# Six of fourteen odd projections moved beside the threshold search

**Profiler page.** How to read it: one execution, slowest core, us unless ns; L and a number is a source line. 1 busy time by engine, 2 the same in 40 slices (tenths; PEclk the granted TensorE clock), 3 DMA queues, 4 the chain that set the end, 5 groups by cost and what they waited for, 6 DMA issues and landing times. The chain is left out here.

```text
span 3388.4 us, 48637 instructions
## 1 busy us (share of the span) xinstructions
PE 2974.6 (88%) x19603; PEld 2704.0 (80%) x19603; DVE 1630.0 (48%) x3018; ACT 841.6 (25%) x1559; POOL 264.5 (8%) x279
## 2 busy tenths in 40 slices
PE   8999799968899999999996996028799999999996
PEld 8998466638799999999995983015499999999995
DVE  2111288747464344333455127988265433443445
ACT  2110167632432000000013112655333000000003
POOL 2000100005000000000000631014100000000000
PEclk9999899985799999999997997559899999999998
DMA  6323310031211111111101431000111111111101
GB/s 233 103 88 109 117 51 2 1 138 49 85 43 63 38 38 39 50 44 56 38 13 36 129 106 43 0 0 4 57 66 50 38 63 38 38 51 38 63 13 52
DMA packets 63287, 193.63 MB, mean 57 GB/s; under 512 B 7812, under 2 KB 32292, under 8 KB 53792
## 3 DMA queue, kind: packets, MB, share of 16 engines
q1 hardware_dynamic: 58176, 172.86, 14.6%
q0 software_dynamic: 3904, 12.46, 1.2%
q10 hardware_dynamic: 1008, 5.41, 0.4%
HBM read 159.68 MB, written 35.36 MB: 58 GB/s over the span
## 5 line engine op out<-in xcount | busy, mean ns | idle before, releaser
L163 PE MATMUL f_up<-f_x_high,f_w_first 128*128 128x352 f32 x1056 | 347.6, 329 | 22.0 <-issue 22.0
L163 PE MATMUL f_up<-f_x_high,f_w_second 128*128 128x352 f32 x1056 | 344.7, 326 | 0.0
L165 PE MATMUL f_up<-f_x_high,f_w_first 128*128 128x352 f32 x1056 | 344.2, 326 | 0.0
L165 PE MATMUL f_up<-f_x_high,f_w_second 128*128 128x352 f32 x1056 | 342.7, 325 | 0.0
L164 PE MATMUL f_up<-f_x_low,f_w_first 128*128 128x352 f32 x1056 | 341.8, 324 | 0.0
L164 PE MATMUL f_up<-f_x_low,f_w_second 128*128 128x352 f32 x1056 | 340.3, 322 | 0.0
L163 PE MATMUL f_down<-f_h_high,f_w_high 128*128 128x352 f32 x960 | 313.4, 326 | 13.9 <-issue 8.7
L165 PE MATMUL f_down<-f_h_high,f_w_low 128*128 128x352 f32 x960 | 309.6, 323 | 0.0
L164 PE MATMUL f_down<-f_h_low,f_w_high 128*128 128x352 f32 x960 | 309.6, 323 | 0.0
L864 DVE TENSOR_TENSOR f_gated<-f_silu,f_up 128x352 f32<-128x352 f32 x108 | 56.2, 521 | 513.5 <-PE f_up L165 513.5
L878 DVE TENSOR_TENSOR xT_sb<-xT_sb,f_down 128x352 f32<-128x352 f32 x384 | 198.4, 520 | 160.9 <-PE f_down L165 160.9
(11 more groups left out here) (479 smaller groups left out, 5885.0 us busy)
## 6 DMA issues: line engine op xcount, KB each, us to landing
f_raw<-w SPq DMA_DIRECT2D x44, 1024.0 KB, 4.8
f_raw__2<-w SPq DMA_DIRECT2D x22, 1024.0 KB, 6.8
pe<-pe_y SPq DMA_DIRECT2D x27, 528.0 KB, 2.9
pe_raw<-w_in_e SPq DMA_DIRECT2D x27, 512.0 KB, 4.0
po<-po_y SPq DMA_DIRECT2D x14, 528.0 KB, 2.9
po_raw<-w_in_o SPq DMA_DIRECT2D x14, 512.0 KB, 4.2
xT_sb<-xT ACTq DMA_DIRECT2D x4, 1056.0 KB, 11.2
ro_x<-po SPq DMA_DIRECT2D x8, 528.0 KB, 3.7
```

The source lines that it names most:

```text
L163: pe.matmul(out, wh, xh, start=n == 0, stop=False)
L165: return pe.matmul(out, wl, xh, start=False, stop=n == depth - 1)
```

**Starting point.**

| what | value |
|---|---|
| median of the timed runs | 3402.14 us (3399.94 to 3403.85) |
| profiled execution, its span | 3390.01 us, 3388.4 us |
| 1900 to 1920 us, odd projection | PE busy 20.00 of 20.00, POOL 15.24, granted clock 1.00 |
| 2020 to 2040 us, rotary | PE 15.34, DVE 16.03, POOL 17.43, clock 0.78 |
| 2140 to 2160 us, search | PE 0.00, DVE 19.28, ACT 15.14, POOL 0.00, clock 0.50 |
| 2220 to 2240 us, search | PE 1.97, DVE 18.01, ACT 15.46, POOL 1.89, clock 0.50 |
| 2280 to 2300 us, attention behind it | PE 17.45, DVE 16.58, ACT 12.86, POOL 10.44, clock 1.00 |

**Computes.**

```python
def _odd_split(proj, pos):
    u, q, kv, iq, ik, iw = _split(proj, ODD_SIZES)
...
def _dsa_select(iq, iw, ik, qpos, kpos, ksel):
    r = jax.nn.relu(jnp.einsum('bthd,bsd->bhts', iq, ik, preferred_element_type=F32))
    score = jnp.einsum('bhts,bth->bts', r, iw)
    score = jnp.where(kpos[None, :] <= qpos[:, None], score, NEG)
    val, idx = lax.top_k(score, ksel)
    return idx, val > 0.5 * NEG
```

**Patch.** The first `dense` call keeps eight tiles (four for pooling, the index weights, queries and keys), and its weight queue gathers the index pages, four behind each weight load, in place of GpSimd. Rotary runs on three index tiles first. The key, value and four query tiles are projected in a new stage, `late_projections`, as 18 units (3 thirds of the tokens by 6 tiles), while VectorE and ScalarE run the search's 31 steps: GpSimd splits weights and tokens, TensorE multiplies, ScalarE evacuates between its counts. Behind that, rotary of five tiles and the turning of the values; the attention no longer carries search steps.

```diff
@@ -255,11 +255,17 @@
             def _(sp):
                 load(sp, 0, 0)
                 load(sp, 1, 1)
+                if pages is not None:
+                    gathered, each = pages[0], DEC_BATCH * N_PAGES // tiles
+                    gathered.begin(sp, k)
+                    gathered.some(sp, k, pages[1], 0, 2 * each)
                 def body(i):
                     for u in range(2):
                         sp.wait_ge(w_split, 2 * i + u - 1)
                         load(sp, 2 * i + u, u)
+                        if pages is not None:
+                            gathered.some(sp, k, pages[1], (2 * i + u) * each, (2 * i + u + 1) * each)
                         if out is not None:
                             store(sp, 2 * i + u - 2, u)
...
@@ -947,6 +953,18 @@
             page = eng.value_load(self.table[0:1, bass.ds(n, 1)], min_val=0, max_val=POOL_PAGES - 1)
             eng.dma_start(self.rows[:, n, 0:k.d[cache].shape[-1]], k.d[cache][bass.ds(page, 1)].rearrange("a p c -> p (a c)")).then_inc(self.arrived, 16)
+    def begin(self, eng, k):
+        self.arrived, table_sem = (self.st.sem(f"{self.name}_{n}") for n in ("arrived", "table"))
+        eng.dma_start(self.table[:], k.d["table"]).then_inc(table_sem, 16)
+        eng.wait_ge(table_sem, 16)
+    def some(self, eng, k, cache, lo, hi):
+        with eng.Fori(lo, hi) as n:
+            page = eng.value_load(self.table[0:1, bass.ds(n, 1)], min_val=0, max_val=POOL_PAGES - 1)
+            eng.dma_start(self.rows[:, n, 0:k.d[cache].shape[-1]], k.d[cache][bass.ds(page, 1)].rearrange("a p c -> p (a c)")).then_inc(self.arrived, 16)
     def wait(self, eng):
         eng.wait_ge(self.arrived, 16 * DEC_BATCH * N_PAGES)
...
@@ -2209,10 +2227,7 @@
     with Stage(nc, "dsa") as st:
         gather = Gather(st, "odd_kv", 2 * P)
-        rot = st.sb("rot", [P, 5, T])
         causal = st.sb("causal", [P, SEQ])
-        vtok = st.sb("vtok", [P, NT, P])
-        vnew = st.sb("vnew", [NEW, P])
         iw = st.sb("iw", [P, NT + 1, IDX_HEADS])
         want, width = (st.sb(n, [P, NT - TOPK_P // P + 1]) for n in ("want", "width"))
         loaded = st.sem("loaded")
@@ -2234,28 +2249,33 @@
             def prefetch(sp):
                 for dst, src in ((want[:], k.d["c_want"]), (width[:], k.d["c_width"]), (causal[:], k.d["c_causal"]),
-                                 (vT, k.d["po"][O_V]), (wT[:], k.d["po"][O_IW, 0:IDX_HEADS])):
+                                 (wT[:], k.d["po"][O_IW, 0:IDX_HEADS])):
                     sp.dma_start(dst, src).then_inc(loaded, 16)
-                sp.wait_ge(loaded, 80)
-            rope(nc, k, "ro", k.d["po"], N_ROPE_O, lambda n: rot[:, n] if n < 5 else index[:, n - 5],
-                 {4: k.d["rot_o"][4], 7: k.d["rot_o"][7]}, prefetch)
+                sp.wait_ge(loaded, 64)
+            rope(nc, k, "ri", [k.d["po"][O_IQ + n] for n in range(3)], 3, lambda n: index[:, n], {2: k.d["rot_o"][O_IK]}, prefetch)
             with nc.Block() as block:
                 @block.vector
                 def _(dve):
                     dve.tensor_scalar(wT[:], wT[:], (IDX_HEADS * IDX_DIM) ** -0.5, None, ALU.mult).then_inc(scaled, 1)
-            turn_tiles(nc, "dsat", k, [(vT[:, j * P:(j + 1) * P], vtok[:, j]) for j in range(NT)] + [(vT[:, SEQ:T], vnew[:])]
-                       + [(wT[:, j * P:min((j + 1) * P, T)], iw[0:min(P, T - j * P), j]) for j in range(NT + 1)])
+            turn_tiles(nc, "dsat", k, [(wT[:, j * P:min((j + 1) * P, T)], iw[0:min(P, T - j * P), j]) for j in range(NT + 1)])
         index_scores(nc, k, idx_rows, index, iw, causal, best, best_s, first, at, chosen)
+        late_projections(nc, k, k.d["w_in_o"], [O_K, O_V, *range(O_Q, O_Q + 4)], k.d["po"], chosen)
+        rot = st.sb("rot", [P, 5, T])
+        vtok = st.sb("vtok", [P, NT, P])
+        vnew = st.sb("vnew", [NEW, P])
+        def value_rows(sp):
+            sp.dma_start(vT, k.d["po"][O_V]).then_inc(loaded, 16)
+            sp.wait_ge(loaded, 80)
+        rope(nc, k, "ro", k.d["po"], 5, lambda n: rot[:, n], {4: k.d["rot_o"][4]}, value_rows)
+        turn_tiles(nc, "dsav", k, [(vT[:, j * P:(j + 1) * P], vtok[:, j]) for j in range(NT)] + [(vT[:, SEQ:T], vnew[:])])
         pages = gather.rows
-        bits = chosen.bit
         chosen_sem = st.sem("chosen")
-        work = lambda j, v, of: round(bits * (j * (j + 1) + 2 * (j + 1) * v / of) / (first * (first + 1)))
         def beside(dve, link, j, n, of):
-            for _ in range(work(j, n, of), work(j, n + 1, of)) if j < first else ():
-                chosen.step(dve, link)
             if j == first - 1 and n == of - 1:
                 chosen.cuts(dve, link)
                 for part in range(chosen.PARTS):
...
@@ -2269,11 +2289,6 @@
                 if j == NT - 2 and n == of - 1:
                     dve.sem_inc(chosen_sem, 1)
-        def beside_act(act, j, n, of):
-            for _ in range(work(j, n, of), work(j, n + 1, of)) if j < first else ():
-                chosen.signs(act)
         def fetch(sp):
             sp.wait_ge(chosen_sem, 1)
             gather.fetch(sp, k, "cache_dkv")
@@ -2281,7 +2296,7 @@
         attend_prompt(nc, k, "dsaa", 4, [
             Branch(rot, rot[:, 4], lambda j: 0, lambda j: (j + 1) * P,
                    lambda j: causal[:, SEQ - (j + 1) * P:SEQ] if j < first else best[:, at[j]:at[j + 1]],
-                   lambda kt: vtok[:, kt])], None, fetch, beside, beside_act=beside_act)
+                   lambda kt: vtok[:, kt])], None, fetch, beside)
         with Stage(nc, "dsas") as ss:
             rows_of = ss.sb("rows_of", [NEW, RT, P])
             loads = ss.sem("loads")
@@ -2291,6 +2306,95 @@
                              wait=gather.wait),
...
+def late_projections(nc, k, w, tiles, out, chosen):
+    SLOTS, ROOM = 4, 2 * NCH
+    with Stage(nc, "late") as st:
+        X, W = Split(st, "x", [P, 2, KT, CH]), Split(st, "w", [P, 2, KT, P])
+        raw = k.oT[:, 4:6, 0:KT * P].rearrange("p u (n c) -> p u n c", n=KT)
+        Y = k.oT[:, 6:8].rearrange("p a (c t) -> p a c t", c=NCH)
+        acc = st.ps("acc", [P, SLOTS, 512])
+        product, evacuated, w_high, w_split, x_high, x_split, chain_sem = map(
+            st.sem, ("product", "evacuated", "w_high", "w_split", "x_high", "x_split", "chain"))
+        w_loaded, stored = st.slots("w_loaded"), st.slots("stored", ROOM)
+        units = [(c, t) for c in range(NCH) for t in tiles]
+        U, n_t = len(units), len(tiles)
+        bits = chosen.bit
+        cols = lambda c: slice(c * CH, (c + 1) * CH)
+        place = lambda n: Y[:, n % ROOM // NCH, n % NCH]
+        first_step = 7
+        with nc.Block() as block:
+            @block.sync
+            def _(sp):
+                def store(n):
+                    c, t = units[n]
+                    sp.wait_ge(evacuated, n + 1)
+                    sp.dma_start(out[t][:, cols(c)], place(n)).then_inc(stored[n % ROOM], 16)
+                for n, (c, t) in enumerate(units):
+                    if n >= 2:
+                        sp.wait_ge(w_split, n - 1)
+                    sp.dma_start(raw[:, n % 2], w[t]).then_inc(w_loaded[n % 2], 16)
+                    if n >= SLOTS:
+                        store(n - SLOTS)
+                for n in range(U - SLOTS, U):
+                    store(n)
+                for slot in range(ROOM):
+                    sp.wait_ge(stored[slot], 16 * len(range(slot, U, ROOM)))
+            @block.gpsimd
+            def _(pool):
+                def split(high_sem, count, split_sem, src, high, low):
+                    pool.tensor_scalar(high, src, chosen.one[:], 1.0, ALU.mult, ALU.mult).then_inc(high_sem, 1)
+                    pool.wait_ge(high_sem, count)
+                    pool.tensor_tensor(out=low, in0=src, in1=high.bitcast(F32), op=ALU.subtract).then_inc(split_sem, 1)
+                for n, (c, t) in enumerate(units):
+                    pool.wait_ge(w_loaded[n % 2], 16 * (n // 2 + 1))
+                    if n >= 2:
+                        pool.wait_ge(product, n - 1)
+                    split(w_high, n + 1, w_split, raw[:, n % 2], W.high[:, n % 2], W.low[:, n % 2])
+                    if n % n_t == 0:
+                        for g in range(2):
+                            rows = slice(g * KT // 2, (g + 1) * KT // 2)
+                            split(x_high, 2 * c + g + 1, x_split, k.xT[:, rows, cols(c)],
+                                  X.high[:, c % 2, rows], X.low[:, c % 2, rows])
+            @block.tensor
+            def _(pe):
+                for n, (c, t) in enumerate(units):
+                    pe.wait_ge(w_split, n + 1)
+                    pe.wait_ge(x_split, 2 * (c + 1))
+                    if n >= SLOTS:
+                        pe.wait_ge(evacuated, n - SLOTS + 1)
+                    multiply(pe, acc[:, n % SLOTS, 0:CH], lambda q: (W.high[:, n % 2, q], W.low[:, n % 2, q]),
+                             lambda q: (X.high[:, c % 2, q], X.low[:, c % 2, q]), KT).then_inc(product, 1)
```

(27 more changed lines are left out.)

**Outcome.** Change in run time: -0.58%.

The kernel after takes 3382.59 us (median of six runs, 3369.12 to 3386.20), the kernel before 3402.82 us: the ratio is 0.9942 (95% interval 0.9924 to 0.9959), 20 us less. 3395 us was forecast, in a range that holds the measured time. The profiled executions, of 3369.12 and 3390.01 us and so each near the lowest of its kernel, differ by as much: spans of 3367.5 and 3388.4 us.

A forecast was written before the change was run, and what follows sets the result against it. Bound in turn by TensorE (odd projection), latency (rotary) and VectorE (threshold search), with GpSimd pacing the new stage; -69 + 29 + 17 + 16 = -7 us gave 3395 us, range 3366 to 3428.

The forecast's parts named there:

- Six tiles, 69 us: Projection stage: storing one tile every 11.44 us, six tiles fewer take about 69 us off the path.
- Pooling no later, since the gathers leave GpSimd: Projection stage: pooling need not end later than the shortened projection; gathers move to the weight queue, work starts some 30 us sooner.
- The new stage paced by GpSimd at 160 us: Search stage: GpSimd's weight and token splits, 136 us, set the pace; 160 us with extras, +29 us over the search's 131.
- Rotary cut in two, +17 us: Rotary: second part and turning of values cost some 36 us, first part gives back 19, so +17 us.
- Attention of the first two query tiles exposed, +16 us: Attention: the first two query tiles, hidden under the search before, become exposed, about +16 us.
- The strongest way to the slower side: Search stage: TensorE stays at half clock, a third takes 7.6 us, stage about 185 us, kernel 3420 us; slower given 0.30.

**Why the prediction had the direction, with one mechanism wrong.**

The gain has one main cause: six of fourteen projection tiles left the path. The projection stage fell from 178.1 to 109.7 us, 68.4 us, and TensorE did their matmuls under the search, where it had been nearly idle (busy for 10.5 of 131 us). With the same order of the stages and the same gathers but all fourteen tiles ahead of the search, the kernel took 3421.08 us, against 3382.59 with six tiles beside it and 3402.82 before. So by the medians the reordering alone costs 18 us, and the projections beside the search return 38. From the first weight load of the projection to the load of the page table behind the attention, in the profiled executions, it is 11 and 34 us (528.8 us before, 540.1 with all tiles ahead, 506.3 after).

**Six tiles, 69 us: right.** A tile was priced at the 11.44 us between two stores; 68.4 us came.

**Pooling no later, since the gathers leave GpSimd: right, and needed.** With the gathers put back on GpSimd and all else as after, the kernel took 3401.60 us, ratio to before 1.0008: TensorE waited 18.5 us for GpSimd's pooling, which ended 26.4 us behind the projection's last product, and nothing was gained. The weight queue took the 32 gathers; the first store came 3 us later for them, the others less than 0.4 us.

**The new stage paced by GpSimd at 160 us: the size was right, the mechanism wrong.** The step that failed is that the split of a weight tile costs GpSimd 5.2 us and sets the pace while the search runs on untouched. A split took 3.5 us (1.13 to round, 2.38 to subtract), GpSimd was busy for 90.7 of 157.7 us and waited for loads and products. What set the stage's end was VectorE, whose search GpSimd held up: the comparison, the candidate and the conditional copy of each step, 167 to 171 ns before, took 700, 632 and 286 ns on average, and each of the 27 long ones ended within 0.03 us of the end of a GpSimd instruction that had started first. With nothing beside it the search took 123.7 us; beside the splits 157.7 us; with most of the splits left out and all loads, matmuls and evacuations kept, 130.0 us. The two errors, splits too dear and the search unhindered, cancelled by chance in the sum: +29 us was forecast, +26.6 measured.

The Trainium skill, page "SBUF — State Buffer", section "Who interferes with whom", says that a VectorE instruction with two inputs in SBUF contends with a GpSimd instruction that reads SBUF, that a plain `tensor_scalar` can contend too in some of its modes, but not the form that writes its accumulator, and that the one that starts second waits for the other's end. The trace agrees: the two-input comparison went from 167 to 700 ns, the plain candidate from 170 to 632, and the accumulating count of 384 columns stayed at 612. The trace before held a sign of it as well: rotary's two-input additions of 1,056 columns took 2.19 us or more on VectorE while GpSimd multiplied, and the last one, behind GpSimd's last multiplication, 1.26 us.

**Rotary cut in two, +17 us: a little too much.** The second part and the turning of the values took 31.4 us, not 36; the first stretch gave back 19.0, as reckoned. Net +12.4.

**Attention of the first two query tiles exposed, +16 us: the term most mis-sized.** It cost 6.9 us (4 to 10 us with the three other kernels of this order, whose attention took 106.6 to 112.5 us). In the trace before, most of its length under the search was waiting for VectorE, and then ScalarE, to come round between steps. TensorE's waits (view of waits, 2132.2 to 2263.3 us: total, times, longest) were for the row maxima, the scaled scores and the copied probabilities:

```profile
PE dsaa_turn L1141 <- POOL dsaa_scores L1256: 47.6, 1, 47.6
...
PE dsaa_scores_acc L1124 <- DVE dsaa_top L1198: 36.3, 1, 36.3
...
PE dsaa_o_acc L1156 <- ACT dsaa_probsT L1267: 30.6, 1, 30.6
```

Freed of the steps, TensorE began its first transposes 11.3 us after the first score (2247.16 against 2235.84 us); before, it was 89.7 us. And part of this work was exposed already: the product of the second tile came only behind the search. The rotary and the attention, 14 us together, are most of what separates the forecast of -7 us from the -20 measured.

**The strongest way to the slower side did not come about.** TensorE's half clock through the stage was the fear. The granted clock averaged 0.78 there; products followed each other by 0.29 us (1.2 GHz) in seven spells of 2 to 6 us, each behind a wait of TensorE (28 us ahead of the first), and by 0.16 us (2.4 GHz) in the rest. The lower clock did come, but in part of the stage. Even so the products were not last: VectorE was.

**What to carry to other kernels.**

Work moved beside a busy engine is to be priced by what it does to that engine's shortest operations as well as by its own length: here operations on seven columns came to wait for 1 to 3 us instructions of GpSimd, and 34 of the 68 us gained went there. A helper whose slack looks ample (pooling ended 38 us before the projections did) is to be looked at again when its neighbour gets shorter; without the move of 32 gathers the whole gain was lost. And an operation that was slow while hidden, for want of turns on a shared engine, is to be priced by its own chain when it comes out into the open.

**What the runs showed of the hardware.**

- GpSimd's `tensor_scalar` on 1,024 columns took 1.13 us with its scalar read from a tile, rounding to the split's type, and 2.78 us in the pooling, with an immediate scalar and in place, in one and the same execution. The attention's scaling, in place too but with its scalar from a tile, took 1.12 us, so being in place is not it; which of the other differences makes it was not tried. The forecast took the dear one.
- VectorE's conditional copy is held by GpSimd too: 171 ns before, up to 1,058 ns beside the splits; the four long ones each ended with a rounding on GpSimd that had started first.
- A wait for the other engine's instruction shows in the trace as a long operation, not as idle time: VectorE's busy time in the search was 118.86 us with nothing beside it and 152.71 us beside the splits, for the same 350 operations.
